# Modulation products of two FFN stages on VectorE, and layer 1's w_out ahead of a modulation group

## The diff under test

Of the modulation loads in the FFN stages of L = 0 and L = 2, all of M = 1 and M = 3 and the first four of M = 2 are multiplied by VectorE: one running sum of 2048 columns per condition, each row of the load scaled by its condition value (`mods_half`). After the fourth load of a group, one step later, TensorE adds the 128 partitions of each sum with a stationary column of ones (`mods_sum`). The other four loads of M = 2 stay on TensorE and move from the down steps to the gate and up steps of L = 0. In L = 0's mixer, w_out is loaded behind the first of the two further groups of M = 0 and ahead of the second (`slot_of` renumbers two slots), the last two of whose products are put between the rows of the output projection; the first w_in load waits until the first four modulation loads have landed; one group of rows of the output projection moves ahead for both mixers. (Layer 1 in the title is the reference's first layer, L = 0.)

```diff
 MIXER_MODS = {0: (0, (1, 2)), 1: (2, (2,))}
-GU_MODS = {0: [[], [(1, 0), (1, 1)]] + [[(1, n)] for n in range(2, 11)], 2: [[(3, n)] for n in range(11)]}
-DOWN_MODS = {0: [[(1, 11)]] + [[(2, n), (2, n + 1)] for n in (0, 2, 4, 6)], 2: [[(3, 11)]]}
+GU_MODS = {0: [[], [(1, 0), (1, 1)], [(1, 2)], [(1, 3), (2, 4)], [(1, 4)], [(1, 5), (2, 5)], [(1, 6)], [(1, 7), (2, 6)],
+               [(1, 8)], [(1, 9), (2, 7)], [(1, 10), (1, 11)]],
+           2: [[(3, n)] for n in range(11)]}
+DOWN_MODS = {0: [[(2, n)] for n in range(4)], 2: [[(3, 11)]]}
+def on_vector(M, n):
+    return M in (1, 3) or (M == 2 and n < 4)
+def conds_of(M):
+    return (0,) if M < 2 else (1, 2)
...
         ybuf = view(12288, 4, D)
+        def mod_sums(L, i):
+            return mix_flat[:, 2048 * i:2048 * (i + 1)] if L == 0 else view(12288 + 2048 * i, 2048)
         diag1 = view(7552, KC, P)
...
+        def slot_of(g, i):
+            return {17: 3, 18: 0}.get(i, i % SLOTS) if g == 0 else i % SLOTS
         def cond_of(L, s):
...
             return gu + [[]] * (11 - len(gu)), down + [[]] * (6 - len(down))
+        def mods_of_step(L, i):
+            return sum(mods_of_ffn(L), [])[i]
+        mod_at, summed_at = {}, {}
+        def sum_bank(L, i):
+            return 6 if L == 2 else 2 if i < 11 else 0
...
             turn = [0, 0]
+            uses = {}
...
                 turn[g] += 1
-                return (turn[g] - 1) % SLOTS
+                j = slot_of(g, turn[g] - 1)
+                uses[g, j] = uses.get((g, j), 0) + 1
+                return j
...
                     j, (g, r) = next_slot(), divmod(n, 4)
+                    mod_at[M, n] = j, uses[int(L >= 2), j]
                     claim(j)
...
                     for s, (lo, w) in enumerate(C1_COLS):
+                        if L == s == 0:
+                            sp.wait_ge(landed[3], 32)
                         if s == SLOTS:
...
                             late_consts()
-                    mods(with_in[1:])
+                    mods(with_in[1:4])
                     for n in range(2):
                         plain(w_out1[L][:, :, n * 512:(n + 1) * 512])
+                    mods(with_in[4:])
                     if L == 0:
...
+            def reserve(L):
+                g = int(L >= 2)
+                j = slot_of(g, turns[g])
+                turns[g] += 1
+                return j, c.up(landed_of(L)[j], 32)
             def take(L):
-                g = int(L >= 2)
-                j = turns[g] % SLOTS
-                turns[g] += 1
-                pe.wait_ge(landed_of(L)[j], c.up(landed_of(L)[j], 32))
+                j, at = reserve(L)
+                pe.wait_ge(landed_of(L)[j], at)
                 return j
+            def skip(L):
+                reserve(L)
+            def mods_sum(L, M, g, bank):
+                j, use = mod_at[M, 4 * g + 3]
+                pe.wait_ge(freed_of(L)[j], use + 1)
+                conds = conds_of(M)
+                for i, cn in enumerate(conds):
+                    for q in range(4):
+                        mm = pe.matmul(psum[32 * q:32 * q + 32, bank, :], sum_sel[:, cn, :],
+                                       mod_sums(L, i)[:, q * 512:(q + 1) * 512], start=(i == 0), stop=(i == len(conds) - 1))
+                mm.then_inc(rows_ready, 1)
+                summed_at[M, g] = c.up(rows_ready)
...
                     mm.then_inc(rows_ready, 1)
+                    c.up(rows_ready)
                 else:
...
                     mods_load(L, r, 7)
+                w_out = [reserve(L), reserve(L)]
...
                 mm.then_inc(conv_sum, 1)
-                if len(groups) > 1:
-                    mods_load(L, 2, 6)
-                    mods_load(L, 3, 6)
+                return w_out
...
-            def out_proj1(L):
-
-                w = [take(L), take(L)]
+            def out_proj1(L, w_out):
+                w = [j for j, _ in w_out]
+                M, groups = mods_of_mixer(L)
...
                 pe.wait_ge(pool_mixed, c.up(pool_mixed))
-                rows(0, 0, pool)
-                rows(0, 1, pool)
+                for n, (j, at) in enumerate(w_out):
+                    pe.wait_ge(landed_of(L)[j], at)
+                    rows(0, n, pool)
+                if len(groups) > 1:
+                    mods_load(L, 2, 6)
                 conv_squares()
...
                 rows(0, 0, sgu)
+                if len(groups) > 1:
+                    mods_load(L, 3, 6)
                 rows(0, 1, sgu)
...
                 c.up(gate_ready)
-                M, groups = mods_of_mixer(L)
+                rows(1, 1, sgu)
                 if len(groups) > 1:
...
                     rows(0, n, conv).then_inc(w_out_done, 1)
-                rows(1, 1, sgu)
                 rows(1, 0, conv).then_inc(w_out_done, 1)
...
                     for M, n in loads:
+                        if on_vector(M, n):
+                            skip(L)
+                            continue
                         mods_load(L, n % 4, 6)
                         if n % 4 == 3:
+                            waiting.append((M, n // 4))
+                def sum_up(i):
+                    for M, n in mods_of_step(L, i - 1):
+                        if on_vector(M, n) and n % 4 == 3:
+                            if L == 0 and i >= 11:
+                                pe.wait_ge(hb_done, last_hidden)
+                            mods_sum(L, M, n // 4, sum_bank(L, i))
                             waiting.append((M, n // 4))
...
                     owed.append(freed_of(L)[j])
+                    sum_up(b)
                     ride(with_gu[b])
...
                     owed.append(freed_of(L)[j])
+                    sum_up(11 + s)
                     ride(with_down[s])
...
                 if L < 2:
-                    mixer1(L)
-                    out_proj1(L)
+                    out_proj1(L, mixer1(L))
                 else:
...
                 act.activation(conv_sq, conv_y, ACT.Square).then_inc(conv_squared, 1)
-                if len(groups) > 1:
-                    copy_rows(6)
                 act.wait_ge(conv_ssum, c.up(conv_ssum))
...
                     .then_inc(root_ready, 1)
+                if len(groups) > 1:
+                    copy_rows(6)
                 act.wait_ge(conv_normed, c.up(conv_normed))
...
                 sg_tok, _ = cover_space(T)
-                with_gu, with_down = mods_of_ffn(L)
+                def copy_groups(i):
+                    for M, n in mods_of_step(L, i - 1) if i else ():
+                        if on_vector(M, n) and n % 4 == 3:
+                            copy_rows(sum_bank(L, i))
+                    for M, n in mods_of_step(L, i):
+                        if not on_vector(M, n) and n % 4 == 3:
+                            copy_rows(6)
                 for n in range(4):
...
                             .then_inc(cover_copied, 1)
-                    for _, n in with_gu[b]:
-                        if n % 4 == 3:
-                            copy_rows(6)
+                    copy_groups(b)
                     if 0 <= b - loads < max(T // 2, 1):
                         copy_gate(b - loads, 4)
-                for loads in with_down:
-                    for _, n in loads:
-                        if n % 4 == 3:
-                            copy_rows(6)
+                for s in range(len(DOWN)):
+                    copy_groups(11 + s)
                 if L == 0:
...
                 link(ins)
+            last_load = [None]
+            def mods_half(L, M, n, kk):
+                g, r = divmod(n, 4)
+                j, use = mod_at[M, n]
+                if kk == 0:
+                    dve.wait_ge(landed_of(L)[j], 32 * use)
+                    if last_load[0] is not None:
+                        given_back, at, last_group = last_load[0]
+                        dve.wait_ge(given_back, at)
+                        if r == 0:
+                            dve.wait_ge(rows_ready, summed_at[last_group])
+                    last_load[0] = freed_of(L)[j], use + 1, (M, g)
+                conds = conds_of(M)
+                for i, cn in enumerate(conds):
+                    for h in range(2):
+                        at = slice(1024 * h, 1024 * (h + 1))
+                        acc, w, by = mod_sums(L, i)[:, at], slot_k2048[j][:, kk, at], cond[:, 2 * r + kk, cn:cn + 1]
+                        if r == kk == 0:
+                            ins = TS(acc, w, by, None, ALU.mult)
+                        else:
+                            if kk:
+                                dve.wait_ge(sums_linked, c.at(sums_linked) - (2 * len(conds) - 1))
+                            ins = STT(acc, w, by, acc, ALU.mult, ALU.add)
+                        if kk and (i, h) == (len(conds) - 1, 1):
+                            ins.then_inc(freed_of(L)[j], 1)
+                        else:
+                            ins.then_inc(sums_linked, 1)
+                            c.up(sums_linked)
...
```

(17 more changed lines are left out.)

## The computation

```python
# first block, layer l: one condition
cond = jax.nn.silu(c)
mod = cond @ ada_w[l] + ada_b[l]                 # (1, 1024) @ (1024, 6144)
shift_m, scale_m, gate_m, shift_f, scale_f, gate_f = jnp.split(mod[:, None, :], 6, axis=-1)
h = rms_norm(x, mix_norm_g[l]) * (1.0 + scale_m) + shift_m
...
x = x + gate_m * (mixed @ w_out[l])
h = rms_norm(x, ffn_norm_g[l]) * (1.0 + scale_f) + shift_f
x = x + gate_f * y                               # y: SwiGLU (l = 0) or experts (l = 1)
# second block, layer l: two conditions, c for the tokens and c_ctx for the context
ml = jnp.split(jax.nn.silu(c) @ w_mod[l] + b_mod[l], 6, axis=-1)
mc = jnp.split(jax.nn.silu(c_ctx) @ w_mod[l] + b_mod[l], 6, axis=-1)
```

## Where the time went without the edit

| what | value |
|---|---|
| time, median of 3 (lowest, highest) | 2950.27 us (2948.96, 2952.73) |
| the profiled execution's own time | 2954.44 us |
| its span | 2952.6 us |
| granted TensorE clock, mean | 0.975 |
| TensorE busy | 2839.2 us, 96% |
| VectorE, ScalarE busy | 649.5 us (22%), 443.0 us (15%) |
| chain that ended last, share of TensorE | 92% |
| matmuls of `mods_load` (L801), 768 records for 48 loads | 95.4 us |
| idle of TensorE ahead of them, to a transfer of ada_w | 13.9 us |
| mean transfer rate over the span | 213 GB/s |

### Profiler output for the unedited kernel

The page is one execution under the profiler, slowest core; times in us unless marked ns, Lnnn a source line. Parts: engine busy times, 40 slices in busy tenths (PEclk is TensorE's granted clock), DMA queues, the critical chain, the costliest instruction groups (busy, mean ns, idle before and its releaser), DMA issues.

```text
span 2952.6 us, 40269 instructions
## 1 busy us (share of the span) xinstructions
PE 2839.2 (96%) x18248; PEld 1378.7 (47%) x18248; DVE 649.5 (22%) x1650; ACT 443.0 (15%) x923; POOL 3.8 (0%) x22
## 2 busy tenths in 40 slices
PE   6899998899999999999999998899999999988999
PEld 4457646433333333333334446444444444464784
DVE  1510005421110111111112228510110022364000
ACT  1110001210000010000013443210010022432000
POOL 0000000000000000000000000000000000000000
PEclk9899999899999999999999999999999999999999
DMA  8857685479999999999981110034343221112441
GB/s 299 317 191 263 256 327 180 170 297 390 380 365 405 362 370 401 361 370 401 363 329 68 57 57 4 29 114 169 130 145 133 107 97 57 57 58 86 148 158 65
DMA packets 241358, 630.09 MB, mean 213 GB/s; under 512 B 12153, under 2 KB 93421, under 8 KB 228766
## 3 DMA queue, kind: packets, MB, share of 16 engines
q1 hardware_dynamic: 241070, 627.29, 56.3%
q0 software_dynamic: 112, 0.17, 0.0%
HBM read 626.37 MB, written 1.05 MB: 212 GB/s over the span
## 4 chain that ended last, share of the span: by engine, by line
PE 92%; DVE 4%; DMA 1%; ACT 1%; issue 1%; SPq 1%; POOL 0%; POOLq 0%; DVEq 0%; ACTq 0%
PE banks L1446 20%; PE banks L1311 18%; PE banks L1351 10%; PE banks L1465 10%; PE banks L1048 10%; PE banks L979 3%; PE banks L1287 3%; PE banks L801 3%; PE banks L853 2%; PE banks L783 2%; PE banks L941 2%; PE banks L1104 1%; PE banks L864 1%; PE banks L1397 1%; PE banks L1419 1%
## 5 line engine op out<-in xcount | busy, mean ns | idle before, releaser
L1311 PE MATMUL banks<-sb_hT,sb_weights 128*128 128x256 f32 (+1 forms) x1792 | 529.9, 456 | 0.0
L1311 PEld LDWEIGHTS banks<-sb_hT,sb_weights 128*128 128x128 f32 x1792 | 338.6, 190 | 191.6 <-issue 162.7
L1446 PE MATMUL banks<-sb_weights,sb_arena 128*32 128x512 f32 x3072 | 340.1, 593 | 1.5 <-ACT sb_arena L1875 1.5
L1351 PE MATMUL banks<-sb_weights,sb_arena 128*128 128x512 f32 x704 | 305.8, 594 | 1.1 <-DMA sb_weights<-ffn_w_down 1.1
L1048 PE MATMUL banks<-sb_weights,sb_hT 128*128 128x512 f32 x656 | 286.5, 592 | 0.0
L1446 PE MATMUL banks<-sb_arena 128*32 128x256 f32 (+1 forms) x3072 | 256.7, 486 | 0.0
L1351 PEld LDWEIGHTS banks<-sb_weights,sb_arena 128*128 128x128 f32 x704 | 132.6, 190 | 169.1 <-issue 167.1
L1446 PEld LDWEIGHTS banks<-sb_weights,sb_arena 128*32 128x32 f32 x3072 | 99.0, 110 | 227.2 <-issue 225.5
L1048 PEld LDWEIGHTS banks<-sb_weights,sb_hT 128*128 128x128 f32 x656 | 123.3, 190 | 146.2 <-issue 145.9
L1446 PEld LDWEIGHTS banks<-sb_arena 128*32 128x32 f32 x3072 | 99.0, 110 | 147.8 <-issue 115.9
L1465 PE MATMUL banks<-sb_weights,sb_hT 128*32 128x512 f32 x1536 | 166.3, 592 | 0.0
(11 more groups left out here) (258 smaller groups left out, 2110.8 us busy)
## 6 DMA issues: line engine op xcount, KB each, us to landing
sb_weights<-moe_w_gate SPq DMA_DIRECT2D x64, 1024.0 KB, 15.1
sb_weights<-moe_w_up SPq DMA_DIRECT2D x64, 1024.0 KB, 17.2
sb_weights<-moe_w_down SPq DMA_DIRECT2D x64, 1024.0 KB, 13.2
sb_weights<-ada_w SPq DMA_DIRECT2D x48, 1024.0 KB, 9.6
sb_weights<-w_mod SPq DMA_DIRECT2D x48, 1024.0 KB, 8.8
sb_arena<-moe_w_gate SPq DMA_DIRECT2D x48, 1024.0 KB, 13.0
sb_arena<-moe_w_up SPq DMA_DIRECT2D x48, 1024.0 KB, 15.1
sb_arena<-moe_w_down SPq DMA_DIRECT2D x48, 1024.0 KB, 16.6
```

The lines of the kernel that those rows point to most:

```text
L1311: mm = pe.matmul(dst, ring[j][:, k, lo:lo + P], hT[:, k, 0:T * P], start=(k == 0), stop=(k == KC - 1))
L1351: mm = pe.matmul(psum[:, bank, :], ffT[:, 8 * kb + k, t * P:(t + 1) * P], ring[j][:, k, :], start=(kb == 0 and k == 0), stop=(kb == 2 and ...
L1446: mm = pe.matmul(psum[32 * q:32 * q + 32, r % 2, 0:2 * w], ex_hT[:, k, g * GROUP:(g + 1) * GROUP], wts[:, q, :, :, :], start=(k == 0), sto ...
```

## Expected

TensorE was taken to set the pace in both FFN stages, transfers the first 34 us. Terms: 25 - 6 + 16.6 + 6 + 3 = 45 us less, so 2906 us, range 2892 to 2925.

## On the chip

The kernel now needs 1.3% less time.

The changed kernel takes 2910.03 us (median of 4, 2906.34 to 2912.93) against 2949.61 us (median of 4): 39.6 us less, a ratio of 0.9867 with a 95% interval of 0.9855 to 0.9879. The profiled execution took 2909.25 us.

A forecast was written before the change was run, and what follows sets the result against it.

The forecast's parts named there:

- TensorE's products: FFN stages of layers 0 and 2: 28 loads of 1.85 us leave TensorE, seven sums come; 25 and 16.6 us less.
- VectorE has the room: Layer 0's FFN: VectorE, busy 4.63 of 95 us, needs about 5 or 10 us per load in 14 or 28 us steps.
- Late weights in layer 0: Layer 0's FFN: five loads in about 30 us need about 345 GB/s, slots held 3 us longer; gives back about 6 us.
- The mixer: Layer 0's mixer: w_out ahead removes TensorE's 8.8 us idle before the output projection; with late last loads, 6 us gained.
- The first 34 us: Kernel start, bound by transfers: 1.5 MB of w_in no longer competes with the first modulation group; 3 us gained.
- The strongest objection: Layer 0: TensorE waits out every VectorE product holding a slot or hidden product; 100 us against 45, about 3000 us.

## Afterwards

### Why the prediction was right, and where it was not

The forecast was 2906 us, 45 us less; measured were 2910.0, 39.6 less. The main cause is the one that was forecast: TensorE, which sets the pace in both FFN stages, no longer multiplies 28 of the modulation loads. By stages, the forecast for layer 0's FFN was 25 - 6 = 19 us and the trace has 16.9; for layer 2's FFN 16.6 and 16.6; for all that lies ahead of the first FFN 6 + 3 = 9 and 5.7.

**TensorE's products: right, and the main cause.** The forecast took 28 loads of 1.85 us off TensorE and put seven sums of 0.9 or 1.85 us in their place, for 16.6 us in layer 2's FFN and 25 us in layer 0's. The sums took 0.99 and 1.85 us. Layer 2's stage became 16.6 us shorter (456.5 to 439.9 us), and with its loads put back on TensorE, nothing else changed, it took 456.5 us again and the kernel 2929.5 us, 19.4 us more. With layer 0's loads put back in the new load order, the stage took 269.3 us instead of 253.0 and the kernel 2920.7 us, 10.7 us more. So undoing the two parts one by one brings back 30.1 of the 39.6 us; in the traces the two stages became 33.5 us shorter.

That layer 2's figure is met to the tenth is partly luck: TensorE waited 1.6 us there for ScalarE's copy behind the cover step, which was not counted, and a weight step took 27.5 us without a modulation load ahead of it instead of 27.66, which about makes up for it.

**VectorE has the room: right.** The estimates were 5 and 10 us for a load with one and two conditions; 4 and 8 operations of 1.28 us take 4.88 and 9.65 us, in steps of 14 and 28 us. The Trainium skill, "VectorE: DVE Perf Modes", in its section on the TRN2 errata, gives (N + 151) / 0.96 ns for a float32 tensor_tensor of N columns: 691 ns for 512, which the 693 ns in the trace of the kernel before bear out. For 1024 that is an estimate of 1224 ns; the scalar_tensor_tensor here, another operation with its condition value per partition, measured 1277.

**Late weights in layer 0: forecast, but too small, and half of its reason is not borne out.** The forecast gave back 6 us, because five loads in two steps ask for 345 GB/s while VectorE keeps a slot longer. TensorE waited 7.6 us for weights, at 321 to 349 GB/s. It waited a further 1.4 us for ScalarE's copy behind the cover step, which was not counted. 25.0 less 7.6 and 1.4, and 1.1 more that the kernel before waited for a down load, is 17.1; the stage became 16.9 us shorter. Three other runs with the same code in this stage waited 5.3, 5.6 and 4.5 us for weights; in these the granted clock also fell to 0.50 behind one or two of the waits, which made the steps there 1.7 to 3.4 us longer, and the stage took 252.9 to 254.4 us. All together the stage lost 8.4 to 9.9 us, not 6.

That VectorE's hold on the slots makes the weights late is not shown. Of the four gate and up loads behind a later step with two modulation loads one came late, by 2.2 us, and in one of those four traces alone. With VectorE leaving out half of its products 5.4 us of waits stayed, and with half the bytes in the loads of M = 2 5.2 us. What all six traces have is 2.2 to 2.5 us right behind the cover step, whose modulation loads used to keep TensorE busy for 3.57 us while the next weights landed, and 2.0 to 3.2 us ahead of the first down load, behind two modulation loads in the queue; there the volume that was forecast fits, 6.3 MB in 17.9 us or 350 GB/s. With the products back on TensorE in the new load order both waits are gone: the removed work had hidden them.

**The mixer: about right in the trace, not resolved by the timings.** 6 us were counted for w_out loaded ahead. From the first projection to the FFN's first hidden product the two traces differ by 5.1 us: an idle stretch of 8.9 us became one of 1.5 us. But with the mixers put back the kernel took 2912.8 us, and 2910.5 us with both halves of w_out awaited together as well; neither can be told from 2910.0. At a like clock (0.72 from 100 to 124 us) the FFN starts at 172.3 us in the kernel before, at 168.0 us with the old order and each half of w_out awaited on its own, and at 166.6 and 167.5 us with the new order. So the waiting by halves, and not the loading ahead, seems to give most of it; these are single traces.

**The first 34 us: wrong.** 3 us were counted because 1.5 MB of w_in would no longer compete with the first modulation group. The group's last product began at 33.27 us instead of 33.67, so the term is 0.4 us. What w_in left free stayed unused; the transfers from 0 to 40 us, each number a mean of 1 us, before and after:

```profile
GB/s 0 4 9 129 180 393 418 410 434 434 426 418 426 426 397 414 388 351 340 420 349 364 336 361 426 426 418 410 364 383 375 379 372 373 369 373 368 359 341 330
```

```profile
GB/s 0 4 8 129 180 434 418 426 401 459 418 426 410 459 369 438 357 365 332 383 372 322 340 393 418 410 442 426 139 25 33 25 16 0 66 260 398 399 386 375
```

After, the transfers fall to 16 to 33 GB/s from 29 to 33 us, and the last load counts as landed only at the end of that trickle. In these 4 us the trace has 14 packets, 0.10 MB in all: two of under 512 bytes and twelve of 8 KB, as much as one row of a modulation load, about one every 0.3 us, at a DMA share of 0.06, a sixteenth. So the last rows of the load itself seem to follow one another on one of the 16 engines while the others have nothing to do. Why they are behind stays open.

**The strongest objection**, that VectorE's products would hold slots and hidden products until TensorE waits them all out (3000 us), did not come: of some 93 us of such products in layer 0, one wait of 2.2 us stood behind one of them in the trace of the changed kernel.

**Not in the forecast at all:** with products on TensorE the new load order alone shortens the way from layer 0's last down step to the next layer's norm by 4.9 us. The sums on VectorE come one step later, the last group is turned in the last down step as before, and that gain is not had.

### What to carry to other kernels

Work of an engine that sets the pace is worth its time in the chain, piece for piece, when it goes to one with room: here 16.6 us forecast and measured in a stage with slack in its transfers. Where the stage comes near the transfer rate, look for the weights that the removed work used to hide, and for what is queued ahead of the weights that are needed first: here these waits stayed when half of the new engine's products were left out. A wait that goes away in one trace says little: look first whether the same code has it in every trace. An idle transfer engine is not by itself a gain: ask which last bytes the next step waits for.

### What was not expected of the hardware

In some of these traces TensorE's granted clock falls to the lower of its two levels, 0.50 (1.2 GHz), within or behind a wait, and the work behind the wait starts at it. In the kernel before it was 1.00 (2.4 GHz) from 124 to 128 us, 0.50 from 132 to 136 us, within the wait of 8.9 us for w_out, still 0.50 from 137 to 141 us, where the first four products of the output projection took 5.89 us, and 1.00 from 142 us on. With the same wait split in two parts, of 3.3 and 1.7 us, it was 0.61 from 132 to 136 us and 1.00 behind that.

The same code does not always get the same clock. Behind the wait of 2.2 to 2.5 us at layer 0's cover step the first half of a weight step took 7.17 us in three traces and 8.86 us in three others. Behind 3.15 us of waiting the first down step took 16.96 us, at 0.50 from 344 to 350 us, where it takes 13.97 us in the changed kernel. And from 100 to 124 us, with TensorE busy for 22.7 to 24.0 of these 24 us, the changed mixer had 0.72 in two traces and 0.86 in three, with the FFN's start at 166.6 and 167.5 us and at 161.8 to 164.3 us. A gain of a few us in a stage with many short waits cannot be read from one pair of traces.
